# Sliding-window attention moved beside the gate steps of the input projection, with the convolution spread over three engines

## The edit

The attention of the first block is cut into 16 slots (`slot_units`), and slot 2g + h runs behind piece h of gate step g, on all engines; three more slots drain it. Gate steps use PSUM banks 0 to 3, the attention 4 to 7. Keys and values are stored zero-padded by head half (`KZ`, `VZ`), so queries need no staging and two halves add up in one PSUM tile that leaves transposed; probabilities are divided by their sum before they are turned. Gates leave PSUM as plain copies, and one sigmoid over all of them stands in the convolution's normalisation. VectorE keeps two convolution chunks; for the other two ScalarE writes the products (`PRD`) and GpSimd adds them. Weight steps, pieces and PSUM banks are counted through over all stages instead of per stage, and stages of steps no longer wait for all banks to be emptied before they begin.

```diff
-DVE_CONV = 3
-POOL_STEPS = 2 * TAPS - 1
+DVE_CONV = 2
+POOL_CONV = KCV - DVE_CONV
+POOL_STEPS = POOL_CONV * (TAPS - 1)
+PRODUCTS = 3
+GATES_FROM = 7
+SLOTS = 16
...
+    def bank(self, s):
+        if self.name.startswith("win") and s >= GATES_FROM:
+            return 2 * (s % 2)
+        return 2 * ((self.first + s) % BANK_SETS)
...
+    def bank_user(self, s):
+        p, x = self, s - 1
+        while True:
+            while x < 0:
+                p = p.prev
+                x += p.n
+            if p.bank(x) == self.bank(s):
+                return p.kinds[x], p.evacs(p.kinds[x], x + 1)
+            x -= 1
...
+            KZ = sb("KZ", [P, 2, L1], where=region)
+            VZ = sb("VZ", [P, 2, 3 * P], where=region)
             SB1 = sb("SB1", [P, 4, L1], where=region)
-            PT1 = sb("PT1", [P, 2, 3 * P], where=region)
-            OS1 = sb("OS1", [P, 3, P], where=region)
+            PT1 = sb("PT1", [P, 2, 3 * P + NMETA], where=region)
+            AO = sb("AO", [P, 4, L1], where=region)
...
+        def slot_units(a, t):
+            it, r = divmod(t, 4)
+            half, r = divmod(r, 2)
+            own = ([1, 0] if r == 0 else [2]) if len(a.qts) == 3 else [r]
+            units = []
+            for x, qt in enumerate(own):
+                k0, nk = a.keys[qt]
+                at = (0, 0) if x == 0 else (SEQ, 3 * P)
+                tiles = [j for j, (c, n) in enumerate(a.vt) if c + n <= nk]
+                units.append((2 * (t % 4) + x, it, half, qt, nk, tiles) + at)
+            return units
...
-            def conv(layer, c0, n):
-                pool.wait_ge(s_evd, ph[f"win{layer}"].evacs("d", 0, 4))
-                c = KCV - 1
-                steps0 = layer * POOL_STEPS
-                y = CONV[:, c, c0:c0 + n]
-                def product(w):
-                    pool.tensor_scalar(PT1[:, w % 2, 0:n], HPAD[:, c, c0 + w:c0 + w + n],
-                                       vec(V_DW + (layer * KCV + c) * TAPS + w), None, ALU.mult).then_inc(s_pcv, 1)
-                pool.tensor_scalar(y, HPAD[:, c, c0:c0 + n], vec(V_DW + (layer * KCV + c) * TAPS),
-                                   vec(V_CB + 4 * layer + c), ALU.mult, ALU.add).then_inc(s_pcv, 1)
-                product(1)
+            def conv_sums(layer, c0, n):
                 for w in range(1, TAPS):
-                    pool.wait_ge(s_pcv, steps0 + 2 * w)
-                    pool.tensor_tensor(y, y, PT1[:, w % 2, 0:n], ALU.add).then_inc(s_pcv, 1)
-                    if w + 1 < TAPS:
-                        product(w + 1)
+                    for x in range(POOL_CONV):
+                        pool.wait_ge(s_prd, (layer * TAPS + w) * POOL_CONV + x + 1)
+                        if w > 1:
+                            pool.wait_ge(s_pcv, layer * POOL_STEPS + (w - 2) * POOL_CONV + x + 1)
+                        at = (x * PRODUCTS + w % PRODUCTS) * L1
+                        y = CONV[:, DVE_CONV + x, c0:c0 + n]
+                        pool.tensor_tensor(y, y, PRD[:, at:at + n], ALU.add).then_inc(s_pcv, 1)
             for i in range(DEPTH):
                 if i == 1:
                     pool.wait_ge(s_pc, ph["win1"].p0)
-                    pool.wait_ge(s_stq, 2 * atts["b1"].it0)
                 pool.memset(HPAD[:, :, 0:TAPS - 1], 0.0).then_inc(s_ms, 1)
-                a = atts[f"b{i}"]
-                pool.memset(QS1[:, :, :], 0.0).then_inc(s_zero, 1)
+                pool.wait_ge(s_ms, 4 + i)
+                for half in range(2):
+                    other = 1 - half
+                    pool.memset(KZ[other * HD:other * HD + HD, half, :], 0.0).then_inc(s_zero, 1)
+                    pool.wait_ge(s_zero, 4 * i + 2 * half + 1)
+                    pool.memset(VZ[:, half, :].rearrange("p (j d) -> p j d", d=P)[:, :, other * HD:other * HD + HD], 0.0)\
+                        .then_inc(s_zero, 1)
+                    pool.wait_ge(s_zero, 4 * i + 2 * half + 2)
                 bias_row_copies(i)
                 c0, n = (0, L1) if i == 0 else (NMETA, SEQ)
-                pool.wait_ge(s_ms, 4 + i)
-                conv(i, c0, n)
-                pool.wait_ge(s_pcv, (i + 1) * POOL_STEPS)
-                pool.wait_ge(s_eva, ph[f"win{i}"].evacs("a", 0, 7))
-                pool.wait_ge(s_zero, i + 1)
-                for loop in pairs_of_heads(pool, a, a.inner):
-                    with loop as it:
-                        for half in range(2):
-                            stage_queries(a, it, half, Q1, 0, L1)
+                conv_sums(i, c0, n)
...
+            def pair_step(p, s, xh, xl, u=None, beside=None):
+                begin(p, s)
                 for h in range(PIECES):
                     groups = []
                     for j in range(2):
                         if p.steps:
                             ps, shared = pair_banks(p, s)[j], p.steps[s][3][1] == SEQ
                         else:
-                            ps, shared = PS[2 * (s % BANK_SETS) + j][:, 0:xh(0).shape[1]], False
+                            ps, shared = PS[p.bank(s) + j][:, 0:xh(0).shape[1]], False
                         groups.append((ps, [(x * 256 + j * P, xh(4 * h + x), xl(4 * h + x)) for x in range(4)],
                                        h == 0 and not (shared and j), h == 1 and not (shared and j == 0)))
-                    piece_product(p, i, s, h, groups, None if u is None else (s_ul, [KC * u + 4 * h + x + 1 for x in range(4)]))
+                    piece_product(p, s, h, groups, None if u is None else (s_ul, [KC * u + 4 * h + x + 1 for x in range(4)]))
+                    if beside:
+                        beside(h)
...
-                all_evacuated(p)
...
+            def first_attention(i):
+                a, p = atts[f"b{i}"], ph[f"win{i}"]
+                def values():
+                    pe.wait_ge(s_eva, p.evacs("a", GATES_FROM))
+                    pe.wait_ge(s_evd, p.evacs("d", GATES_FROM))
+                    pe.wait_ge(s_zero, 4 * (i + 1))
+                    for j, (c, nt) in enumerate(a.vt):
+                        last = pe.transpose(PS[6][0:nt, j * P:(j + 1) * P], Q1[:, 4, c:c + nt], IDENT)
+                    last.then_inc(s_vt, 1)
+                def scores(t):
+                    if t >= 2:
+                        pe.wait_ge(s_ex, a.unit0 + t - 1)
+                    for _, it, half, qt, nk, _, at, _ in slot_units(a, t):
+                        q0, nq = a.qts[qt]
+                        last = pe.matmul(PS[4 + t % 2][0:nq, at:at + nk], Q1[:, it, q0:q0 + nq], KZ[:, half, 0:nk],
+                                         start=True, stop=True)
+                    last.then_inc(s_sc, 1)
+                def turn(t):
+                    if t == 0:
+                        pe.wait_ge(s_vs, a.kv0 + 1)
+                    else:
+                        pe.wait_ge(s_pt, a.unit0 + t)
+                    pe.wait_ge(s_o, a.unit0 + t + 1)
+                    for _, it, half, qt, nk, tiles, at, to in slot_units(a, t):
+                        nq = a.qts[qt][1]
+                        for x, j in enumerate(tiles):
+                            c, nt = a.vt[j]
+                            last = pe.transpose(PS[6][0:nt, to + x * P:to + x * P + nq], SB1[0:nq, t % 4, at + c:at + c + nt],
+                                                IDENT[0:nq, 0:nq])
+                    last.then_inc(s_tp, 1)
+                def times_values(t):
+                    it = t // 4
+                    if t % 4 == 0 and it:
+                        pe.wait_ge(s_ao, 4 * i + it)
+                    pe.wait_ge(s_pt, a.unit0 + t + 1)
+                    units = slot_units(a, t)
+                    for y, (_, _, half, qt, _, tiles, _, to) in enumerate(units):
+                        q0, nq = a.qts[qt]
+                        for x, j in enumerate(tiles):
+                            nt = a.vt[j][1]
+                            last = pe.matmul(PS[7][:, q0:q0 + nq], VZ[0:nt, half, j * P:(j + 1) * P],
+                                             PT1[0:nt, t % 2, to + x * P:to + x * P + nq],
+                                             start=t % 4 == 0 and x == y == 0,
+                                             stop=t % 4 == 3 and y == len(units) - 1 and x == len(tiles) - 1)
+                    last.then_inc(s_pv, 1)
+                def slot(t):
+                    if t == 0:
+                        values()
+                    if t < SLOTS:
+                        scores(t)
+                    if 0 <= t - 2 < SLOTS:
+                        turn(t - 2)
+                    if 0 <= t - 3 < SLOTS:
+                        times_values(t - 3)
+                return slot
...
-                straight(f"win{i}", 0, L1)
-                pe.wait_ge(s_eva, ph[f"win{i}"].evacs("a", 0, 15))
-                attention(f"b{i}")
+                slot = first_attention(i)
+                straight(f"win{i}", 0, L1, beside=slot)
+                for t in range(SLOTS, SLOTS + 3):
+                    slot(t)
```

(214 more changed lines are left out.)

292 lines of the change are left out of this document (134 added, 158 removed).

## What the kernel has to compute

```python
def first_block(...):
    h = layer_norm(concat([meta, x]))                # L = 272 rows
    for i in range(2):
        u = h @ w_in[i]                              # q, k, v, conv value and gate, two sigmoid gates
        y_attn = sliding_window_attention(q, k, v, sinks[i], rel_bias) @ w_attn_proj[i]
        y_conv = conformer_conv(u[..., V_END:GLU_END], ...) @ w_conv_proj[i]
        mix = (sigmoid(u[..., GLU_END:GA_END]) * y_attn
               + sigmoid(u[..., GA_END:GC_END]) * y_conv) @ w_out[i]
        h = layer_norm(ALPHA * h + mix)
        f = swiglu(h, ...) if i == 0 else moe_swiglu(h, ...)
        h = layer_norm(ALPHA * h + f)
    return h[:, N_META:]

# attention: 8 query heads of 64, 2 key/value heads; per query block of 128: the 16 meta keys, the block
#   before and its own; bias, softmax with a sink logit, times the values
# conformer_conv: h = val * sigmoid(gate); depthwise causal convolution of 31 taps over 512 channels;
#   layer norm; silu
def reference(...):
    x = first_block(...)
    return second_block(x, ...)                      # neighbourhood and window attention, SwiGLU, modulated
```

## Where the time went without the edit

| | |
|---|---|
| time before | 3487.79 us (median of 3; 3481.81 to 3491.05) |
| profiled execution | 3495.14 us; span 3493.4 us |
| busy over the span | PE 93%, weight loads 88%, VectorE 58%, ScalarE 45%, GpSimd 16% |
| granted TensorE clock, mean | 0.952 |
| chain that ended last | PE 82%, VectorE 9%, ScalarE 4%, issue 2% |

### Profiler output for the unedited kernel

How to read it: one execution, slowest core, us unless ns; L and a number is a source line. 1 busy time by engine, 2 the same in 40 slices (tenths; PEclk the granted TensorE clock), 3 DMA queues, 4 the chain that set the end, 5 groups by cost and what they waited for, 6 DMA issues and landing times.

```text
span 3493.4 us, 64859 instructions
## 1 busy us (share of the span) xinstructions
PE 3257.5 (93%) x26454; PEld 3073.7 (88%) x26454; DVE 2014.5 (58%) x3240; ACT 1562.7 (45%) x2670; POOL 568.5 (16%) x671
## 2 busy tenths in 40 slices
PE   7779998779999999999999998999999999988898
PEld 7669998569999999999999996789999999965798
DVE  6855559454555555667457645584466636765555
ACT  4335443344444444455335445453354424544544
POOL 3500008400000000113001412160012300130000
PEclk9779999589999999999999999999999999988999
DMA  5313544336788877555345440243454435440253
GB/s 221 128 49 134 183 146 156 96 125 237 291 300 296 293 285 276 197 197 202 115 154 191 175 163 27 73 150 129 150 188 170 161 109 182 147 167 1 85 197 105
DMA packets 106058, 580.68 MB, mean 166 GB/s; under 512 B 17105, under 2 KB 29521, under 8 KB 52858
## 3 DMA queue, kind: packets, MB, share of 16 engines
q1 hardware_dynamic: 89376, 489.54, 39.7%
q0 software_dynamic: 13568, 84.91, 7.0%
q10 hardware_dynamic: 2842, 2.34, 0.2%
HBM read 575.08 MB, written 11.04 MB: 168 GB/s over the span
## 4 chain that ended last, share of the span: by engine, by line
PE 82%; DVE 9%; ACT 4%; issue 2%; POOL 1%; DMA 1%; ACTq 0%; SPq 0%; DVEq 0%; POOLq 0%
PE PS L1003 70%; PE PS L1166 4%; DVE CONV L1846 3%; DVE WL L1605 3%; PE PS L1145 2%; PE PS L1040 2%; PE PS L1155 1%; POOL TMP L910 1%; ACT WH L1296 1%; PE PS L1120 1%; PE PS L1185 0%; ACT PT L1457 0%; DVE RSTD L1622 0%; PE PS L1124 0%; DVE TMP L1701 0%
## 5 line engine op out<-in xcount | busy, mean ns | idle before, releaser
L1605 DVE TENSOR_TENSOR WL<-RAW,WH 128x1024 fp32r<-128x1024 f32 (+1 forms) x1018 | 1164.9, 1147 | 929.1 <-ACT WH L1296 922.4
L1003 PE MATMUL PS<-UH,WH 128*128 128x256 f32 (+1 forms) x5536 | 1537.7, 284 | 87.9 <-DVE WL L1605 23.6
L1003 PE MATMUL PS<-UL,WH 128*128 128x256 f32 (+1 forms) x5536 | 1525.3, 282 | 0.0
L1003 PE MATMUL PS<-UH,WL 128*128 128x256 f32 (+1 forms) x5536 | 1525.2, 282 | 0.0
L1296 ACT ACTIVATE WH<-RAW 128x1024 fp32r<-128x1024 f32 (+1 forms) x1018 | 985.1, 969 | 1035.5 <-PE PS L1003 1009.8
L1003 PEld LDWEIGHTS PS<-UH,WH 128*128 128x128 f32 x5536 | 1044.0, 191 | 115.4 <-issue 99.6
L1003 PEld LDWEIGHTS PS<-UH,WL 128*128 128x128 f32 x5536 | 1043.2, 191 | 0.0
L1003 PEld LDWEIGHTS PS<-UL,WH 128*128 128x128 f32 x5536 | 1042.6, 191 | 0.5
L1003 PE MATMUL PS<-HIDH,WH 128*128 128x256 f32 (+1 forms) x2112 | 547.8, 280 | 0.0
L1003 PE MATMUL PS<-HIDH,WL 128*128 128x256 f32 (+1 forms) x2112 | 544.6, 278 | 0.0
L1003 PE MATMUL PS<-HIDL,WH 128*128 128x256 f32 (+1 forms) x2112 | 544.4, 278 | 0.0
(11 more groups left out here) (186 smaller groups left out, 2546.2 us busy)
## 6 DMA issues: line engine op xcount, KB each, us to landing
RAW<-in_w_gu SPq DMA_DIRECT2D x255, 1024.0 KB, 4.9
RAW<-in_w_dn SPq DMA_DIRECT2D x168, 704.0 KB, 4.1
MRAW<-in_w_mod POOLq DMA_DIRECT2D x36, 1024.0 KB, 6.2
TMP<-in_w_mod POOLq DMA_DIRECT2D x36, 1024.0 KB, 7.2
RAW<-in_w_in SPq DMA_DIRECT2D x30, 1024.0 KB, 6.2
RAW<-in_w_na SPq DMA_DIRECT2D x20, 1024.0 KB, 4.9
RAW<-in_w_o SPq DMA_DIRECT2D x12, 1024.0 KB, 4.9
RAW<-in_w_proj SPq DMA_DIRECT2D x8, 1024.0 KB, 4.9
```

The source lines that it names most:

```text
L1003: last = pe.matmul(ps[:, a:b], w, m[:, a:b], start=first and a == 0, stop=final and b == n)
L1605: dve.tensor_tensor(WL[slot][:, 0:hi - lo], RAW[:, s % RAW_SLOTS, lo:hi], WH[slot][:, 0:hi - lo].bitcast(F32), ALU.subtract).then_inc(s_lo, 1)
```

## Measured

The kernel now needs 1.0% less time.

| | before | after |
|---|---|---|
| median of 8 runs each | 3481.69 us | 3443.93 us |
| ratio after to before, 95% interval | | 0.990 (0.9868 to 0.9932) |
| span of the profiled execution | 3493.4 us | 3430.3 us |
| busy: VectorE, ScalarE, GpSimd | 2014.5, 1562.7, 568.5 us | 1969.4, 1621.5, 526.6 us |

A forecast was written before the change was run, and what follows sets the result against it. It took VectorE and a serial chain between engines as bounds in turn; minus 39 and minus 36 us for the layers, at most 5 us of drains saved, 10 us against, about minus 72: 3416 us, range 3394 to 3442.

The forecast's parts named there:

- the counting of slots: All stages: places counted through save a few drains, at most 5 us together.
- minus 39: Layer 0: sum of shorter steps ahead, longer gate steps, removed attention stage, drain tail and sigmoid block, in us.
- minus 36: Layer 1: much the same gain in us, with fewer query tiles but part of its taps inside the 65 us.
- VectorE's total work as the pace of the gate steps: Layer 0 gate steps: residuals 21, taps 28, attention some 35 us; 85 us instead of about 67, plus 18.
- lockstep of the engines: Gate steps: sixteen slots of 9 us instead of 5.3, 144 us, no layer gain, about 3500 us; slower 0.03.
- The 10 us set aside for uneven slots: Attention slots: 10 us added for one engine waiting for another's longer turn, set against the drains saved.
- start to first gate step: Layer 0, three steps before the gates: three taps shorter each, minus 5 us.
- attention alone: Layer 0: the stage of 62 us in which the attention runs alone goes.
- drain: Layer 0: a tail of three attention slots stays, about 6 us.
- The sigmoid block: Layer 0, before the convolution's normalisation: sixteen sigmoids as one block, partly behind the reciprocal, plus 4 us.

## Afterwards

### Why the prediction was wrong: the overlap came out as a ring, and the counting of slots was worth five times its share

The direction was right; the size (3416 us, minus 72) was not: the kernel got 35 us faster by the ratio. Two terms failed, in opposite directions, so that the total missed by less than its main term did: that is luck. (The terms of the sum as written, minus 39, minus 36, minus 5 and plus 10, make minus 70, not 72.)

**The main cause: attention beside the gate steps brought 17 us instead of 75.** The prediction took VectorE's total work as the pace of the gate steps, 85 us in layer 0, and counted on minus 39 and minus 36 us for the two layers. They brought minus 5.7 and minus 11.3. In layer 0 VectorE worked only 65.65 us in the gate steps (residuals 22.3 where 21 were forecast, taps 19.3 for 28, the attention's part some 23 for 35), and they took 102. ScalarE and VectorE took turns. Half a gate step carries one slot of the attention. In these half steps ScalarE's exponentials waited for VectorE's maxima; behind them in ScalarE's order stood its products for the convolution and the rounding of the next weight piece; VectorE's residual waited for that rounding, and behind the residual in VectorE's order stood the next maxima. One turn took 6.45 us, of which 1.66 or 0.82 were products that nobody in this ring of waits needed. With VectorE's slot put ahead of its residual, and no work added or removed, the gate steps of layer 0 fell from 102 to 83 us, both layers together by 36.4 us, and the kernel from a ratio of 0.990 to 0.977. The two layers are then 53 us shorter than before the change; the other 22 of the 75 stayed away even so, and only parts of them are explained below. The prediction named lockstep of the engines as what could make it end slower, at 9 us a slot and about 3500 us; by the terms of its own sum that would be 59 us more in each layer, some 3535. The lockstep was there, at 6.45 us a slot. The 10 us set aside for uneven slots were far too few.

**The allowance for uneven slots missed a second wait.** TensorE could not begin a new head pair before ScalarE had copied the last one out of PSUM, and that copy stood behind ScalarE's rounding and gate copies: two half steps of 9.1 and 8.4 us among the 6.45 ones of layer 0. Moving the copy to the head of the half step alone brought 11.8 us in the two layers. With VectorE's order mended as well it brought about 1 us, so the two are not added.

**The stage that was removed was smaller than taken, and what it replaced was faster.** In layer 0 the account, read from the chains of waits before and after, is: start to first gate step, 57.2 us before and 54.6 after, minus 2.6 (forecast minus 5); gate steps from 62 to 102, plus 40 (forecast plus 18, from 67 to 85); attention alone, 58.4 us gone (forecast 62, which took in the last taps); drain 8.9 (forecast 6); normalisation from 13.8 to 17.8, plus 4 (forecast plus 4). Sum minus 8, from the first matmul to the output projections (minus 5.7 by the rounding of weight pieces, which runs ahead of the matmuls); forecast minus 39. The forecast had the old gate steps at 67 us, where they took 62: one of VectorE's taps started every 0.42 us once GpSimd had finished its own chunk, and a mean over the whole stage (0.686) hid that. In layer 1 the gate steps went from 56 to 94 us, and 57 us of attention alone went away.

**The sigmoid block cost what was forecast.** The gates' sigmoids, taken as one block in the convolution's normalisation, ran for 3.83 us behind the square root, with one load of ScalarE's function table more than before (1.28 us) and VectorE's reciprocal beside them: plus 4 us in all.

**Counting slots through all stages brought 26 us where at most 5 were forecast.** That term was taken as the removal of waits for emptied PSUM banks. Put back alone, those waits cost 5.2 us, as forecast. The rest came from the ring buffers for weights. Three stages of the second block have 65 steps; the four landing slots (the buffers that weight loads arrive in) and the four slots of split pieces began at 0 again with each stage, so the first step of the next stage fell into the slot that the last step still used: its load could not start until that step was split, and its split had to wait for a piece two back, not four. TensorE stood still about 6 us at each. In the kernel before, around the first of the three ends (total, times, longest):

```profile
PE PS L1003 <- DVE H L1714: 6.0, 1, 6.0
```

The profile ends this wait with VectorE's last update of `H`, which empties a bank. But that update stood in VectorE's order behind residuals whose pieces ScalarE had rounded late, and ScalarE had waited 6.7 us for TensorE to leave a piece slot (chain of waits: start us, us, what):

```profile
1959.14 1.07 ACT WH L1296
...
1960.23 1.23 DVE WL L1605
...
1964.65 0.41 DVE H L1714
```

In the kernel after no such wait is left, and ScalarE's longest wait for TensorE there is 1.7 us instead of 7.1:

```profile
ACT WH L1345 <- PE PS L986: 9.1, 8, 1.7
```

In the kernel before, counting only the piece slots through changed nothing in the whole time (ratio 0.9993) and at most 1.2 us at an end; only the landing slots, under 1.5 us an end; both together took 20.2 us off the three ends. The code showed this: 65 is not a multiple of 4. The prediction had the lengths of the stages at hand and didn't divide.

**Net.** Minus 17 and minus 26 make minus 43, near the far end of the interval of the measured ratio (minus 24 to minus 46). Of the other 20 us between the two profiled executions, 16 lie in two stretches where other kernels with the same code show either value; 4 are not located. The split rests on stretches of equal work and not on whole times: the kernel before with nothing but both kinds of slot counted through measured a ratio of 0.9907 (0.9878 to 0.9936), as low as the whole change's 0.990, though only 20.2 us of that are found where its code differs. The 17 us of the two layers stand on eight traces: 430.1 to 433.9 us in four with the change's code there, 445.5 to 451.2 in four with the attention by itself.

**VectorE's taps are slower beside GpSimd.** In the changed kernel the ring keeps taps and GpSimd's additions mostly apart, and the mean tap in the gate steps of layer 0 is recorded with 487 ns; in the kernel with VectorE's slot ahead of its residual they meet, and it is 746. In that one trace 21 taps with GpSimd's additions beside them for nine tenths of their time or more took 991 to 1026 ns each, the 23 others 482 to 497. (Taps overlap a little: four in a row took 2.78 us there and 1.72 in the changed kernel.) Part of what opening the ring gave was lost to this: VectorE was busy 78.81 us in the gate steps for 65.65. The Trainium skill, "SBUF — State Buffer", section "Who interferes with whom", says that a VectorE instruction with two SBUF inputs contends with a GpSimd instruction that reads SBUF; a tap reads two SBUF tensors, GpSimd's addition reads two as well, and the trace agrees.

### What to carry to other kernels

When work is laid beside other work, adding up each engine's load gives only the floor. Follow one item through the order of every engine and ask what stands in front of it: if A waits for B, and behind that item on B stands something A waits for before its next item, the engines take turns, whatever their idle time; moving the item that nobody waits for soon (here a residual needed four pieces later) behind the one that somebody waits for now opened the ring with no work added (102 us to 83). It can bring work together that was apart, as the taps and GpSimd's additions here. Where ring buffers restart with each stage, divide the length of each stage by the number of slots: here 65 steps over 4 slots cut the prefetch short at three seams. With two such buffers in series both must be mended before the gain shows (under 1.5 us an end with either, 6.4 to 7.0 with both).

### What the runs showed of the hardware

The same matmuls, at a granted clock of 1.00 in all eleven traces, ran at different paces. The stretch from the rounding of weight piece 796 to that of piece 910, with about 3.6 us of waits on TensorE before and after alike, took 331.3 us in four of the traces and 340.0 to 342.2 in the seven others. 60 us inside it in the kernel before and in the kernel after hold 512 and 532 matmuls (start and end, length, then busy us and count of TensorE, its weight loads, VectorE, ScalarE and GpSimd, then granted clock, DMA share, GB/s):

```profile
2770.00:2830.00 60.00, 60.00 (x512) 60.00 (x511) 21.36 (x28) 16.77 (x24) 0.00 (x0) 1.00 0.26 85
```

```profile
2729.00:2789.00 60.00, 60.00 (x532) 60.00 (x531) 21.37 (x28) 17.27 (x25) 0.00 (x0) 1.00 0.28 95
```

The pace is not one of the whole execution: pieces 380 to 440 took 143.8 us in eight traces, the kernel before among them, and 146.8 in three, of which one is fast in the other stretch. Kernels with the same code there show either value, but no kernel was traced twice, so what sets it stays open. Eight executions of the kernel after lie 38 us apart (3432.0 to 3470.0 us), so small changes are better read from stretches of the same work, in several traces, than from the whole time.

A switch of ScalarE's table took 1.28 us, with the next instruction 0.02 us behind it, in the normalisation of layer 0 after (start us, us, engine, line, operation):

```profile
201.06 1.28 ACT L1361 ACT_TABLE_LOAD   x1
202.36 0.49 ACT L1361 ACTIVATE STD<-PS,EPST 128x272 f32<-128x272 f32 x1
202.86 1.28 ACT L1667 ACT_TABLE_LOAD   x1
204.16 3.83 ACT L1667 ACTIVATE SG<-SG 128x4352 f32<-128x4352 f32 x1
208.01 1.28 ACT L1368 ACT_TABLE_LOAD   x1
```

The Trainium skill, "ScalarE: Activation LUTs", section "What ACT_TABLE_LOAD costs", gives about 1283 ns for the load, as here, and about 1380 ns for a drain on top. The trace does not show the drain: the square root starts at 202.36, the load began at 201.06. The measurement decides, and the sigmoid block's extra load is counted here with 1.28 us.
